# An earlier bias load, shorter rows in a background cast, and a later use of turned probabilities in a two-layer decoder trunk

### What is the reference?

```python
def hybrid_layer(x, valid, pos, rel_bias, g_pre, w_in, conv_w, sinks, w_branch, w_out, g_post):
    h = rms_norm(x, g_pre)
    proj = h @ w_in                                  # (B, Lp, 8448)
    (aq, ak, av, ag, rq, rk, rv, rg, cb, cc, cx, cg, merge) = jnp.split(proj, _split_points(), axis=-1)
    ya = sliding_window_attention(aq, ak, av, sinks, rel_bias, valid) * jax.nn.silu(ag)
    yr = retention(rq, rk, rv, valid, pos) * jax.nn.silu(rg)
    yc = short_conv_mixer(cb, cc, cx, conv_w, valid) * jax.nn.silu(cg)
    branch_out = jnp.einsum('blgc,gcd->blgd', jnp.stack([ya, yr, yc], axis=2), w_branch)
    gates = jax.nn.sigmoid(merge.reshape(B, Lp, N_BRANCH, D_MODEL))
    mixed = jnp.sum(gates * branch_out, axis=2) @ w_out
    return x + rms_norm(mixed, g_post)
```

### What was edited?

A number in `LAG` puts `PV` one unit later behind the DMA that turns its probabilities. A number in `FIRST` puts the load of the bias rows right behind the store of the diagonals (position -42), where it was at 0.16, behind the first stores of cast weights. The background cast is given a limit of 4096 on the last dimension of its DMA. `TURN`, which says from which chunk on DMA does the turnings, stays as it is.

```diff
@@ LAG @@
        'pD': 2.8,
-       'pDPV': 7.5,
+       'pDPV': 8.5,
@@ FIRST @@
          'meta': 13.0,
-         'bld': 0.16,
+         'bld': -41.9,
          'bias': 9.0}
@@ pool_program, kind "bg" @@
                     e.dma_start(out=bass.AP(wb_h, l * total + off, [[kc * n, 128], [1, kc * n]]),
                                 in_=bass.AP(wp_h, l * total + off, [[kc * n, 128], [1, kc * n]])
+                                max_dma_last_dim=4096
                                 ).then_inc(d_bg[a % 4], 16)
```

More of the change, by code:

```diff
@@ L1716, in pool_program @@
                     e.dma_start(out=bass.AP(wb_h, l * total + off, [[kc * n, 128], [1, kc * n]]),
-                                in_=bass.AP(wp_h, l * total + off, [[kc * n, 128], [1, kc * n]])
+                                in_=bass.AP(wp_h, l * total + off, [[kc * n, 128], [1, kc * n]]),
+                                max_dma_last_dim=4096
                                 ).then_inc(d_bg[a % 4], 16)
```

### Where does the old version spend its time?

One profiled execution on the slowest core, in us unless ns is written; L12 is line 12 of the kernel. 1 busy time (PEld: TensorE's weight loads), 2 busy tenths in 40 slices (PEclk: granted clock), 3 DMA queues, 4 the chain that ended last, 5 costly groups with the idle time before them and its releaser, 6 DMA issues.

```text
span 2742.9 us, 54866 instructions; the slowest of 8 cores (2732.4 to 2742.9 us)
## 1 busy us (share of the span) xinstructions
PE 2649.6 (97%) x15924; PEld 1284.2 (47%) x15924; DVE 1894.7 (69%) x5043; ACT 1080.8 (39%) x2236; POOL 910.0 (33%) x820
## 2 busy tenths in 40 slices
PE   3999999999999999999999999999999999999996
PEld 2455545445454544544444444444444444444442
DVE  3767858577576775857668585776858577685753
ACT  2444535344353444524344243333424333333322
POOL 1013342433324333343323423333342433334243
PEclk9999999999999999999999999999999999999998
DMA  9969857767678766765567696877859688786562
GB/s 197 223 165 229 241 172 218 212 199 204 192 207 230 205 202 196 193 196 187 192 195 206 182 245 202 227 242 199 215 172 234 220 218 224 214 213 201 160 213 98
DMA packets 278074, 558.13 MB, mean 203 GB/s; under 512 B 163904, under 2 KB 164936, under 8 KB 270472
## 3 DMA queue, kind: packets, MB, share of 16 engines
q1 hardware_dynamic: 270632, 509.48, 61.6%
q0 software_dynamic: 7152, 45.16, 10.5%
HBM read 507.10 MB, written 78.71 MB: 214 GB/s over the span
## 4 chain that ended last, share of the span: by engine, by line
PE 88%; DMA 5%; DVE 4%; issue 2%; POOL 1%; SPq 1%; ACT 0%; DVEq 0%; POOLq 0%; ACTq 0%
PE ps L947 57%; PE ps L1124 12%; PE ps L1137 7%; PE ps L974 4%; DMA mx<-Gscr 1%; DMA w_bf<-wr 1%; PE ps L993 1%; PE ps L1025 1%; PE ps L1009 1%; PE ps L961 1%; DVE f L1685 1%; DMA wr<-w_packed 1%; PE ps L1065 1%; PE ps L1093 1%; PE ps L1096 0%
## 5 line engine op out<-in xcount | busy, mean ns | idle before, releaser
L947 PE MATMUL ps<-hT,wr 128*128 128x512 bf16 x7808 | 1776.3, 381 | 6.1 <-DVE cga L1492 1.7
L947 PEld LDWEIGHTS ps<-hT,wr 128*128 128x128 bf16 x7808 | 743.8, 98 | 861.9 <-issue 25.7
L1230 ACT ACTIVATE k<-ps 128x512 bf16<-128x512 f32 x384 | 228.5, 595 | 676.3 <-PE ps L947 663.9
L1810 POOL TENSOR_TENSOR x<-f,x 128x512 f32<-128x512 f32 (+1 forms) x130 | 180.7, 1402 | 569.1 <-DVE f L1685 569.1
L1659 DVE SCALAR_TENSOR_TENSOR f<-k,ps 128x512 f32<-128x512 bf16 x384 | 256.0, 685 | 152.1 <-PE ps L1124 149.1
L1790 POOL TENSOR_TENSOR f<-f 128x512 f32<-128x512 f32 (+1 forms) x136 | 164.9, 1213 | 487.2 <-DVE f L1659 486.6
L1511 DVE CUSTOM_DVE_ANT_0 f<-ps,bias,nsink 128x256 f32<-128x256 f32 (+2 forms) x520 | 214.5, 469 | 133.7 <-PE ps L993 128.3
L1242 ACT ACTIVATE p<-f,ast 128x256 bf16<-128x256 f32 (+2 forms) x520 | 216.3, 488 | 81.6 <-DVE ast L1511 81.6
L1137 PE MATMUL ps<-wr,mx 128*128 128x512 bf16 x1024 | 227.4, 380 | 3.3 <-POOL mx L1800 3.3
L1800 POOL TENSOR_TENSOR mx<-f 128x512 bf16<-128x512 f32 x128 | 171.6, 1341 | 76.7 <-DVE f L1659 66.6
L1217 ACT ACTIVATE f<-ps 128x512 f32<-128x512 f32 (+1 forms) x204 | 115.1, 570 | 169.2 <-PE ps L947 165.6
(11 more groups left out here) (177 smaller groups left out, 2977.7 us busy)
## 6 DMA issues: line engine op xcount, KB each, us to landing
wr<-w_bf SPq DMA_DIRECT2D x285, 512.0 KB, 5.4
wr<-w_bf SPq DMA_DIRECT2D x120, 768.0 KB, 5.8
wr<-w_bf SPq DMA_DIRECT2D x45, 1024.0 KB, 6.1
wr<-w_bf SPq DMA_DIRECT2D x120, 384.0 KB, 5.3
x<-x SPq DMA_DIRECT2D x64, 512.0 KB, 6.5
x<-xs SPq DMA_DIRECT2D x64, 512.0 KB, 6.8
xs<-x SPq DMA_DIRECT2D x32, 512.0 KB, 7.2
out<-x SPq DMA_DIRECT2D x32, 512.0 KB, 4.7
```

Source lines behind the costliest of these rows:

```text
L947: ins = e.matmul(ps[slot[0]][:, 0:c.W], lhsT=w[:, k, col:col + 128], rhs=x[:, k, 0:c.W], start=(k == 0), stop=(k == 7))
L1230: e.activation(out=k[:, 0:c.W], in_=ps[slot[0]][:, 0:c.W], func=AF.Tanh, scale=0.5).then_inc(done["tme"], 1)
L1810: e.tensor_tensor(out=x[0:r, hs], in0=z[0:r, :], in1=x[0:r, hs], op=ALU.add).then_inc(done["za"], 1)
```

### How long did it take before?

| what | before |
|---|---|
| time, median of 3 runs | 2747.5 us |
| the profiled execution's own time | 2744.44 us |
| its span in the trace, slowest core | 2742.9 us |
| TensorE busy (matmuls) | 2649.6 us (97%) |
| VectorE, ScalarE, GpSimd busy | 1894.7, 1080.8, 910.0 us |
| DMA, tenths in the first 8 of 40 slices of 68.6 us | 9969 8577 |
| casting DMA queue (software) | 7152 packets, 45.16 MB |
| other DMA queue (hardware) | 270632 packets, 509.48 MB |

### Faster or slower?

Run time stayed within half a per cent, down by 0.32%.

The kernel after the change is 0.9968 times as long as before, 95% interval [0.9957, 0.9978]: 8.8 us less (0.0032 of 2747.97 us, the median of 12 runs of before). The profiled execution took 2739.47 us and its span is 2737.5 us (2742.9 before).

The account below looks back on a forecast made before the run. TensorE was taken as the bound, busy 2649.6 of 2742.9 us; 17.8 - 4 - 1, less for a late bias, made about 11 us gained: 2736 us, between 2724 and 2750.

Parts of the forecast that it names:

- The issue and the landing: Bias load, first 70 us: issued at 15 to 25 us, landing by 53 to 63 against a need at about 50.5.
- The bias wait as a term: TensorE's 16.1 us wait for the bias load: 4 to 14 us won at the load's old duration, more if faster.
- The clock as a term: Eight matmuls of line 947 after the bias wait: 3.41 us where 1.73 is usual, about 1.7 us to win.
- What is taken back: First stores queue behind the bias, so casting loads waiting for them come little earlier, DMA engines full: some 4 us lost.
- TensorE's start: TensorE's start hangs on its first weights and the norm, and may slip by 1 us.
- The other two parts: Second layer's later turnings remove about 1 us of TensorE's waits; background cast in shorter rows, 0 to 1 us either way.
- The sum: Whole kernel: 17.8 - 4 - 1 for a bias in time, less where it lands late; likeliest about 11 us gained.

### Why was the prediction right, and where not?

**The main cause.** The load of the bias rows is issued 7.1 us earlier and takes 3.7 us less, so the rows now land 1.9 to 3.3 us after TensorE needs them, where it was 11.6 to 17.0 us. TensorE's wait for them fell from 14.3 to 2.5 us on the mean of the eight cores, and the stretch between the first and the second chunk shrank by 9.6 us. With the bias load moved and nothing else changed, the kernel took 0.9971 [0.9960, 0.9981] of the time before; with all three parts 0.9968 [0.9957, 0.9978]; with the bias load put back and the other two parts kept 0.9996 [0.9984, 1.0008].

**The issue and the landing: right.** The forecast had the load issued at 15 to 25 us, not ahead of the casting loads, because the store that it must follow stands behind other loads in the queue, and landing by 53 to 63 us at its old duration. It was issued at 17.4 to 23.5 us and landed at 51 to 56, at the early end, after 31.0 to 35.9 us.

**The bias wait as a term: 16.1 us forecast at most, 11.8 measured.** The 16.1 is the slowest core's; the mean of the cores was 14.3, and 2.5 of it remained.

**The clock as a term: 1.7 us forecast, 1.5 won on the mean of the cores.** The argument was that eight matmuls took 3.41 us after the long wait and would take 1.73 without it. Before, the two groups of eight matmuls behind the wait lost 1.9 us against full speed on the mean of the cores (1.6 to 2.4 on each); after, 0.5. Six of the eight cores lost nothing, though waits of 1.9 to 3.0 us were left. The slowest core lost 1.3 us after a wait of 2.4 us (3.15 us for the first eight in the timeline, 1.89 at full speed), and one other 2.6 us after 3.3 us.

**What is taken back: about 4 us forecast, 3.7 measured, and by another way.** This step failed, and its size was right by luck. It said that the stores, now behind the bias in the queue, would hold back the casting loads of the weights while the DMA engines are full. GpSimd, which issues the casting loads, did wait longer for these stores: 76 us on the mean of the cores in the first 190 us, 40 before. But in the full change no core shows a wait of TensorE for a weight load in those 190 us. Most of the loss came through ScalarE: TensorE, now some 10 us earlier, drew ScalarE to the squares of the second chunk's input, for its norm, before that input had landed (0.8 to 9.2 us of wait on each core, 0 before), the drains of the gates' matmuls that stand behind them in ScalarE's order came late, and TensorE waited for a gate, 1.4 us on the mean of the cores at the first such matmul, with a group of eight at a lowered clock behind it on three of the eight cores. The stretch between the first two chunks, less the wait for the bias and the speed lost behind it, went from 129.04 to 132.75 us. With these squares placed later in the order, ScalarE's wait was gone and the stretch 129.94 us: 2.8 of the 3.7 us are shown to be this wait, the cause of the other 0.9 stays open.

**TensorE's start, 1 us later forecast: not shown.** The start of ScalarE's copy of the attention's values in the first chunk lies at 38.1 us in the full change, on the mean of the cores, and at 37.1 before, but at 37.4 with the bias load alone moved and at 36.6 with the squares placed later.

**The other two parts, 0 to 1 us forecast each: right for the cast, not shown for the turned probabilities.** The background cast in shorter rows made its packets 2.4 times as many (17376 against 7152) and its largest pieces slower (17.7 against 12.7 us), and chunks 3 to 9, beside which it runs, took 999.6 us in both kernels. The later use of the turned probabilities removed TensorE's waits for them (1.4 us on the slowest core before, 2.3 on the mean of the cores, none on any core after). But the second layer up to its last chunk took 1125.6 us after and 1123.6 before, and 1121.6 to 1125.1 in other runs with the same order: 1 us can't be told from that spread, and whether it is won stays open.

**The sum.** 11 us were forecast as likeliest, 8.8 measured, with an interval of 6.0 to 11.8, so the forecast lies within it. The terms 16.1 + 1.7 - 4 - 1 make 12.8, which the forecast lowered for a load that lands late. On the mean of the cores they measured 11.8 + 1.5 - 3.7 = 9.6 between the first two chunks, less 1.0 before the first chunk and 0.4 in the rest: 8.2 us. The one term well off is the wait for the bias, 4.3 us too large: the slowest core's wait stood for all, and 2.5 us of it were left.

### What carries over to other kernels?

Before an early load is priced, ask what its semaphore lets run earlier and which in-order engine then meets a load that used to be in time: here it was ScalarE at the next chunk's input, two steps away from the bias. Price a wait by the mean of the cores and not by the profiled core alone, and the clock behind it too: a short rest of the wait kept the clock low on some cores and not on others. A load with many small pieces beside a stream of large ones was slow here because of its company, so its place in time mattered more than its size.

### What did the runs show of the hardware?

The same load of 512 KB in 1024 pieces took 34.0 us (mean of the cores) beside nine casting loads and 4.8 us without them, seven times less.

The granted clock can fall after a short gap, and need not. Kernel after, slowest core, in four stretches (columns: us; busy of TensorE, its weight load, VectorE, ScalarE, GpSimd; granted clock; DMA share; GB/s):

```profile
47.00:53.00 6.00, 5.95 (x52) 3.04 (x52) 4.00 (x12) 0.60 (x1) 0.00 (x0) 1.00 1.01 201
53.00:55.60 2.60, 0.27 (x9) 0.17 (x7) 2.44 (x5) 0.00 (x0) 0.00 (x0) 0.92 1.03 369
55.60:59.00 3.40, 3.30 (x9) 1.19 (x9) 3.18 (x8) 0.59 (x1) 0.00 (x0) 0.56 1.05 312
59.00:61.00 2.00, 2.00 (x11) 0.66 (x10) 1.70 (x7) 0.00 (x0) 0.53 (x1) 1.00 1.06 236
```

TensorE was busy up to 53 us, idle for 2.4 us, and ran the next 3.4 us at 0.56 on the mean, most of it at the lower of its two levels (1.2 GHz), before it was at full speed again. On another core of the same execution the gap was longer, 2.98 us, and the clock stayed at 1.00 in it and behind it:

```profile
52.80:55.70 2.90, 0.00 (x0) 0.00 (x0) 2.74 (x5) 0.00 (x0) 0.00 (x0) 1.00 1.01 265
55.80:59.60 3.80, 3.80 (x17) 1.43 (x17) 3.48 (x9) 0.59 (x1) 0.54 (x1) 1.00 1.06 404
```

Before the change the gap on the slowest core was 16.1 us. TensorE's timeline behind it on the slowest core, before and after (start us, us, what):

```profile
67.20 3.62 PE L947 MATMUL ps<-hT,wr 128*128 128x512 bf16 x8
70.75 2.59 PE L974 MATMUL ps<-wr,hTm 128*16 128x512 bf16 x8
```

```profile
56.08 3.15 PE L947 MATMUL ps<-hT,wr 128*128 128x512 bf16 x8
59.16 1.89 PE L974 MATMUL ps<-wr,hTm 128*16 128x512 bf16 x8
```

Against 1.89 us for eight at full speed, the gap of 16.1 us cost 1.73 + 0.70 = 2.4 us of speed and this gap of 2.4 us 1.3. Over the cores of four traces at this place (before, the full change, the bias load alone moved, the squares later): of 19 gaps of 1.4 to 3.3 us, five cost 1.3 to 2.6 us and 14 nothing; all five gaps of 4.1 to 6.6 us cost 1.1 to 2.5, and all eight of 11.6 to 17.0 us 1.6 to 2.4. So the length of the gap alone does not tell a short gap that costs from one that does not, and what does is not shown.
